# Filter taps on two row halves of TensorE, with the second filter layer on 128 partitions and a separate wait for the decay table

### Which function is being tuned?

```python
def hyena_filter(n, w1, b1, freq, w2, b2, w3):      # n = 256
    ...
    z = jnp.concatenate([t, jnp.cos(ang), -jnp.sin(ang)], axis=-1)      # 256 x 33
    fr = freq.astype(f32)
    hdn = jnp.sin(fr * (z @ w1.astype(f32) + b1.astype(f32)))           # 256 x 64
    hdn = jnp.sin(fr * (hdn @ w2.astype(f32) + b2.astype(f32)))         # 256 x 64
    h = (hdn @ w3.astype(f32)).reshape(n, 2, HY_WIDTH)                  # two sides of 1024
    ...
    h = h * jnp.exp(-t * jnp.abs(deltas))[:, None, :]
    two_sided = jnp.concatenate([h[:, 0], jnp.zeros((1, HY_WIDTH), f32), h[:0:-1, 1]], axis=0)
    return two_sided / jnp.sum(jnp.abs(two_sided), axis=0, keepdims=True)
```

### Which lines change?

The second filter layer is made on 128 partitions (the weights of layer 2 are loaded twice, side by side, and the 64 bias and frequency values are copied to partitions 64 to 127 by one more small load on ScalarE's queue). The third weight matrix is loaded in two halves, side 0 on partitions 0 to 63 and side 1 on partitions 64 to 127. Each tap product uses the 64 rows of its own side, and the pieces run in the order 0, 2, 1, 3, so that neighbours use different halves of the array's rows. The semaphore that counted the third matrix and the decay table together is split: the tap products wait for their weights, and the first multiplication on VectorE waits for the decay.

```diff
-        self.small_in, self.filter_in, self.dft_in = s("small_in"), s("filter_in"), s("dft_in")
+        self.small_in, self.w3_in, self.decay_in, self.dft_in = s("small_in"), s("w3_in"), s("decay_in"), s("dft_in")
...
-        self.hd = q[0:64, 2048:3072].rearrange("p (i n) -> p i n", i=4)
+        self.hd = q[:, 2048:3072].rearrange("p (i n) -> p i n", i=4)
...
-        self.zt, self.w1, self.w2 = q[0:33, 4096:4352], q[0:33, 4352:4416], q[0:64, 4416:4480]
+        self.zt, self.w1, self.w2 = q[0:33, 4096:4352], q[0:33, 4352:4416], q[0:64, 4416:4544]
...
-        self.w3, self.decay = room.qk[0:64, 0:2 * HY], room.qk[:, 2 * HY:4 * HY].rearrange("p (t d) -> p t d", t=2)
+        self.w3, self.decay = room.qk[:, 0:HY], room.qk[:, 2 * HY:4 * HY].rearrange("p (t d) -> p t d", t=2)
...
-        for dst, src in ((self.zt, a["z_t"]), (self.w1, a["e_filt_w1"][0]), (self.w2, a["e_filt_w2"][0])):
+        for dst, src in ((self.zt, a["z_t"]), (self.w1, a["e_filt_w1"][0]), (self.w2[:, 0:64], a["e_filt_w2"][0]), (self.w2[:, 64:P], a["e_filt_w2"][0])):
             eng.dma_start(dst, src).then_inc(self.small_in, 16)
...
-        eng.dma_start(self.w3, a["e_filt_w3"][0]).then_inc(self.filter_in, 16)
+        for side in range(2):
+            eng.dma_start(self.w3[64 * side:64 * side + 64, :], a["e_filt_w3"][0][:, side * HY:(side + 1) * HY]).then_inc(self.w3_in, 16)
...
-        eng.dma_start(self.decay, a["decay"].rearrange("(p t) n -> p t n", p=P)).then_inc(self.filter_in, 16)
+        eng.dma_start(self.decay, a["decay"].rearrange("(p t) n -> p t n", p=P)).then_inc(self.decay_in, 16)
...
-        pe.wait_ge(self.small_in, 48)
+        pe.wait_ge(self.small_in, 64)
...
-        nc.tensor.matmul(ps[0:64, 3, SEQ:2 * SEQ], self.w2, self.hd[:, 3, :], start=True, stop=True).then_inc(self.dense, 1)
+        nc.tensor.matmul(ps[:, 3, SEQ:2 * SEQ], self.w2, self.hd[0:64, 3, :], start=True, stop=True).then_inc(self.dense, 1)
...
-            yield n, n // 4, n % 4
+            yield n, n // 4, (0, 2, 1, 3)[n % 4]
...
-                pe.wait_ge(self.filter_in, 32)
+                pe.wait_ge(self.w3_in, 32)
             self.wait_bank(pe, 0, n)
-            self.core.nc.tensor.matmul(self.bank(0, n), self.hd[:, 3, t:SEQ:2], self.w3[:, side * HY + j * BANK:side * HY + (j + 1) * BANK],
+            rows = slice(64 * side, 64 * side + 64)
+            self.core.nc.tensor.matmul(self.bank(0, n), self.hd[rows, 3, t:SEQ:2], self.w3[rows, j * BANK:(j + 1) * BANK],
                                        start=True, stop=True).then_inc(self.dense, 1)
...
+            w = 64 * (i + 1)
+            hd = self.hd[0:w]
+            if i:
+                self.tail_there(dve)
-            link(dve, nc.vector.tensor_scalar(hd[:, 0, :], core.ps[0:64, 3, i * SEQ:(i + 1) * SEQ], core.col(f"f_b{i + 1}")[0:64],
-                                              core.col("f_fr")[0:64], ALU.add, ALU.mult))
+            link(dve, nc.vector.tensor_scalar(hd[:, 0, :], core.ps[0:w, 3, i * SEQ:(i + 1) * SEQ], core.col(f"f_b{i + 1}")[0:w],
+                                              core.col("f_fr")[0:w], ALU.add, ALU.mult))
...
+            if n == 0:
+                dve.wait_ge(self.decay_in, 16)
             dve.wait_ge(self.dense, n + 3)
...
+        at = COL_AT["f_b1"]
+        act.dma_start(core.cols[64:P, at:at + 3], a["cols"][0:64, at:at + 3]).then_inc(self.consts, 16)
...
+    filt.tail_there = lambda dve: dve.wait_ge(enter.consts, 48)
```

More of the change, by code:

```diff
@@ L846, in taps @@
                 pe.wait_ge(self.sined, 2)
-                pe.wait_ge(self.filter_in, 32)
+                pe.wait_ge(self.w3_in, 32)
             self.wait_bank(pe, 0, n)
-            self.core.nc.tensor.matmul(self.bank(0, n), self.hd[:, 3, t:SEQ:2], self.w3[:, side * HY + j * BANK:side * HY + (j + 1) * BANK],
+            rows = slice(64 * side, 64 * side + 64)
+            self.core.nc.tensor.matmul(self.bank(0, n), self.hd[rows, 3, t:SEQ:2], self.w3[rows, j * BANK:(j + 1) * BANK],
                                        start=True, stop=True).then_inc(self.dense, 1)
     def args(self, dve):
-        core, nc, hd, link = self.core, self.core.nc, self.hd, self.core.dve_chain
+        core, nc, link = self.core, self.core.nc, self.core.dve_chain
         TWO_PI_HI = float(np.float32(6.28125))
@@ L901, in sines @@
             act.wait_ge(self.arg_ready, i + 1)
-            self.core.nc.scalar.activation(self.hd[:, 3, :], self.hd[:, 2, :], ACT.Sin).then_inc(self.sined, 1)
+            w = 64 * (i + 1)
+            self.core.nc.scalar.activation(self.hd[0:w, 3, :], self.hd[0:w, 2, :], ACT.Sin).then_inc(self.sined, 1)
     def tap_outs(self, dve):
```

### Where does the old version spend its time?

How to read it: one execution, slowest core, us unless ns; L and a number is a source line. 1 busy time by engine, 2 the same in 40 slices (tenths; PEclk the granted TensorE clock), 3 DMA queues, 4 the chain that set the end, 5 groups by cost and what they waited for, 6 DMA issues and landing times. The chain is left out here.

```text
span 1803.7 us, 22788 instructions
## 1 busy us (share of the span) xinstructions
PE 1741.3 (97%) x8520; PEld 1395.5 (77%) x8520; DVE 1169.8 (65%) x2142; ACT 918.9 (51%) x1493; POOL 47.0 (3%) x67
## 2 busy tenths in 40 slices
PE   8999999999998999999999999999999999999998
PEld 3766788777786877778777777788887787778886
DVE  5663466598437456767866774778646866578744
ACT  4333454333336356655656556467535656547743
POOL 0100000000000010000100010000000002000000
PEclk9999999999999999999999999999999999999999
DMA  8655312121335335443544444555554444455562
GB/s 314 214 180 205 106 47 71 50 71 67 140 105 187 106 89 176 134 141 111 179 137 142 162 130 163 183 169 189 204 189 159 129 165 139 165 163 187 187 211 80
DMA packets 116164, 268.25 MB, mean 149 GB/s; under 512 B 5388, under 2 KB 9773, under 8 KB 115864
## 3 DMA queue, kind: packets, MB, share of 16 engines
q1 hardware_dynamic: 111384, 252.26, 42.1%
q0 software_dynamic: 3696, 11.98, 2.1%
q10 hardware_dynamic: 976, 2.57, 0.4%
HBM read 265.66 MB, written 1.13 MB: 148 GB/s over the span
## 5 line engine op out<-in xcount | busy, mean ns | idle before, releaser
L144 DVE TENSOR_TENSOR qw_rest<-weights,qw_lead 128x1024 fp32r<-128x1024 f32 (+2 forms) x428 | 516.3, 1212 | 393.4 <-ACT qw_lead L325 390.6
L325 ACT ACTIVATE qw_lead<-weights 128x1024 fp32r<-128x1024 f32 (+2 forms) x428 | 446.9, 1049 | 466.0 <-PE psum L171 430.9
L171 PE MATMUL psum<-qw_lead,b_h_pair 128*128 128x512 f32 (+1 forms) x960 | 320.5, 399 | 3.2 <-ACT b_gates L2826 1.4
L171 PEld LDWEIGHTS psum<-qw_lead,b_h_pair 128*128 128x128 f32 x960 | 181.0, 189 | 43.7 <-issue 3.7
L171 PE MATMUL psum<-qw_rest,b_h_pair 128*128 128x512 f32 (+1 forms) x480 | 186.5, 389 | 0.0
L164 PE MATMUL psum<-b_h_pair,qw_lead 128*128 128x512 f32 x512 | 178.4, 393 | 2.0 <-DVE b_h_pair L663 2.0
L171 PE MATMUL psum<-e_h_lead,qw_lead 128*128 128x512 f32 x320 | 141.1, 441 | 1.8 <-DVE e_qT L1450 1.4
L165 PE MATMUL psum<-b_h_pair,qw_rest 128*128 128x256 f32 x512 | 142.6, 279 | 0.0
L171 PE MATMUL psum<-e_h_lead,qw_rest 128*128 128x512 f32 x320 | 125.8, 393 | 0.0
L171 PE MATMUL psum<-e_h_rest,qw_lead 128*128 128x512 f32 x320 | 124.9, 390 | 0.0
L164 PEld LDWEIGHTS psum<-b_h_pair,qw_lead 128*128 128x128 f32 x512 | 95.9, 187 | 24.3 <-DVE b_h_pair L663 2.9
(11 more groups left out here) (481 smaller groups left out, 3029.1 us busy)
## 6 DMA issues: line engine op xcount, KB each, us to landing
weights<-in_w_in SPq DMA_DIRECT2D x48, 1024.0 KB, 5.0
weights<-in_o_w_in SPq DMA_DIRECT2D x32, 1024.0 KB, 5.3
weights<-in_w_mlp_up SPq DMA_DIRECT2D x32, 1024.0 KB, 5.4
weights<-in_w_mlp_down SPq DMA_DIRECT2D x32, 1024.0 KB, 4.8
weights<-in_e_w_in SPq DMA_DIRECT2D x26, 1024.0 KB, 4.9
weights<-in_w_mod SPq DMA_DIRECT2D x24, 1024.0 KB, 6.7
weights<-in_e_w_out SPq DMA_DIRECT2D x8, 1024.0 KB, 4.8
weights<-in_o_w_out SPq DMA_DIRECT2D x8, 1024.0 KB, 4.8
```

Of the source, the lines that this page charges most:

```text
L144: return eng.tensor_tensor(self.rest[at], src, self.lead[at].bitcast(F32), ALU.subtract)
L171: mm = nc.tensor.matmul(out, l, r, start=start and i == 0, stop=stop and i == 2)
L325: self.core.nc.scalar.activation(self.buf.lead[self.at(u)], self.raw(u), ACT.Copy).then_inc(self.lead_ready, 1)
```

### What were the times without the change?

| what | value |
|---|---|
| time, median of three runs | 1805.01 us (1804.17 to 1806.54) |
| the profiled execution's own time | 1805.85 us |
| its span in the profile | 1803.7 us |
| TensorE (PE) busy | 1741.3 us, 97% of the span |
| VectorE (DVE) busy | 1169.8 us, 65% |
| ScalarE (ACT) busy | 918.9 us, 51% |
| mean granted TensorE clock | 0.993 |

### What did the forecast say?

The prediction took the opening to be bound by the landing of `x`, behind weight blocks in a busy DMA queue, not by the filter. Its sum was 1805.0 - 0.3 + 0.3 = 1805.0 us, between 1802.0 and 1807.8 us.

### What happened to the run time?

The kernel needs nearly the same time, 0.15% more.

The changed kernel takes 1807.71 us (median of 20 runs, 1804.58 to 1810.28), the kernel before 1804.45 us (median of 20, 1803.83 to 1807.96). The ratio is 1.0015, with a 95% interval from 1.0008 to 1.0022: slower by about 2.7 us (3.3 us between the two medians), where no change was forecast.

A forecast was written before the change was run, and what follows sets the result against it.

The forecast's parts named there:

- a term of the sum: Opening, SyncE's loads ahead of `x`: two added loads, some 0.6 us issue time each, mostly hidden, perhaps 0.3 us not.
- The sum's other term: Behind 26 us: less pressure on TensorE was to gain 0.3 us.
- the shorter tap work ends in the wait for `x`: First 30 us: of perhaps 3 us gained in the filter's tap products and multiplications, almost nothing reaches the end.
- The way to lose that the prediction called the strongest: Opening: later issues push `x` by 1.2 us, a clock fall costs 2.5 us: 1808.7 us; slower by over 0.2%: chance 0.09.

### Why was the prediction wrong?

The forecast was 1805.0 us and no change; measured were 1807.71 us and a ratio of 1.0015 (1.0008 to 1.0022), some 2.7 us. The time lies inside the stated range, 1802.0 to 1807.8 us, at its upper end; what failed is that nothing would be lost.

**Main cause: the added loads hold up SyncE's list, `x` lands about 2.3 us later, and the first dense product follows it one to one.** The change adds one load of the small weights and one of the third matrix to SyncE's list ahead of the big transfers, and one tiny load on ScalarE's queue. In the seven profiles with all these loads SyncE issued the decay table, the first transfer of 1 MB, at 6.74 to 7.02 us, in the three without them at 5.45 to 5.46 us; and in all eleven profiles `x` landed 13.4 to 13.5 us after the decay table had landed. Over the three profiles without these loads `x` landed at 25.24 us on average (24.80 to 26.11), over the seven with all of them at 27.57 us (26.09 to 28.25). The kernel before with nothing but these loads had it at 27.53 us; its time, 1806.78 us (ratio 1.0007, 0.9998 to 1.0016), is not by itself clear of no change. Idle matrix products were then put ahead of the turn (four small matrix products that wait for VectorE) in both kernels, which kept TensorE's clock whole on the way from `x` to the first dense product. The changed one took 1806.07 us and the kernel before 1803.47 us; their ratios to the kernel before differ by 0.0013, or 2.3 us, with an interval from about 0.0001 to 0.0025 when the two intervals' half-widths are added in squares. The way from `x` to the first dense product was 27.46 us in both.

**The step that failed was a term of the sum.** The prediction put 0.3 us on the added loads: each was to take some 0.6 us of SyncE's issue time, "most of this is hidden behind the full DMA queue". None of that was hidden: the two loads took 0.63 and 0.65 us of SyncE's time, and the decay table was issued 1.28 us later (6.74 us in place of 5.46). The queue is not full there. The prediction's own row has the DMA engines busy without a break only from 4.5 us, and the added loads are issued by 4.1 us; nor is a busy engine at its full rate, for in the kernel before the engines moved 182 GB/s from 4.5 to 6 us and 392 GB/s from 12 us on. Between the two kernels with idle products the busy share of the first 6 us fell from 58% to 43%, and the rate from 6 to 9 us from 300 to 226 GB/s. From 12 us on both ran at 392 to 393 GB/s, so nothing was caught up.

The other 1.1 us of the 2.36 us between these two profiles is the decay table's own transfer, which landed 7.0 us after its issue and not 5.9. Whether the added loads cause this part is not shown: it took 5.9, 5.9 and 7.2 us without them and 5.9 to 8.1 us with all of them. It was luck of this kind that `x` landed at the same place in the first profiles of the two kernels: the changed one issued the decay table 1.29 us later, but had it in 5.9 us in place of 7.2. The sum's other term, 0.3 us gained by less pressure on TensorE behind 26 us, did not show: with the clock whole the way from `x` was the same in both.

**That the shorter tap work ends in the wait for `x` was right.** The first four tap products fell to 2.00 us (from 3.71 us with the clock whole, and from 5.13 us in the first profile, where it had fallen), a later pair from 1.99 to 1.14 us, and TensorE only waited longer for the turn (7.45 us for 2.44 in the first profiles). The Trainium skill, in "TensorEngine Tiling (Array Packing)", section "Theoretical Speedup", has up to a factor of 2 for a contraction of at most 64 rows; the trace has 1.75 for such a pair (1.99 to 1.14 us). The same page says under "PSUM Bottleneck" that tiling leaves the copy out of PSUM as it is, and the trace agrees: the first four multiplications on VectorE took 2.48 us in the changed kernel and 2.48 us in the kernel before with the idle products.

**The way to lose that the prediction called the strongest is close to what came.** It had the later issues push `x` by 1.2 us and a clock fall cost another 2.5 us, 1808.7 us in all, and stood for a loss of over 0.2%, with a chance of 0.09; the loss was 0.15%. Its first part is the main cause above. Its second, the clock, is a real loss, but mostly not the change's. When TensorE waits ahead of the turn, its granted clock falls to 0.50 (1.2 GHz) for the turn and the spectrum, and the way from `x` to the first dense product grows from 27.46 us to between 28.96 and 30.72 us. It fell in all three profiles of the changed kernel, but also in one of two of the kernel before, after only 3.64 us of waiting. Filling the wait with idle products gained 1.6 us by the ratios and 2.2 us between medians in the changed kernel (1.0012 to 1.0003, 1808.27 to 1806.07 us) and about as much in the kernel before (ratio 0.9990, 0.9981 to 0.9998, some 1.8 us). So the clock costs both kernels about 2 us; by the profiles it cost the changed one 2.4 us on average and the kernel before 1.4 us (2.9 us in one of two), but so few profiles settle nothing, and the times do not resolve the difference. The Trainium skill, in "TensorE: Matmul & The Clock Gate", section "Loop structure matters more than you think", warns that a long wait for a transfer ahead of products lets them run cold; here the wait was for VectorE's reduction, which stands behind the landing of `x`, and the trace agrees, with 1.09 us for the turn in place of 0.63.

**What stays open.** Which of the added loads costs most was not isolated: with the third matrix in one load `x` landed at 25.64 us, which points to its split, but that is one profile of a kernel whose products had changed too. Longer clock falls between 560 and 660 us were seen in four of the seven profiles with all the added loads (in one of them only near 640 us) and in none without them. In the three with both falls longer, the time from the first dense product to the end was 1.0 to 1.9 us above that of the first two profiles of the changed kernel; what sets these falls off, and how much of the 2.7 us they are, is open.

### What carries over to other kernels?

An extra small load is not cheap ahead of the point at which the DMA queue fills: there its issue time moved every later transfer, so read the DMA share and rate at the place where the load is issued before calling it hidden. Whether it would be free behind a full queue no run here tried. When an engine is sped up ahead of a fixed arrival, the gain is only idle time. And one profile of each kernel can mislead: here the landing of `x` varied by 1.1 to 2.0 us between executions of the same code, as much as the effect.

### What did the runs show of the hardware?

`x` landed 14.0 to 14.3 us after SyncE had begun to issue it in every profile, whether it was issued at 10.75 or at 14.14 us, so its issue time tells its landing. It also landed 13.4 to 13.5 us after the decay table had landed, in every profile; all that moved it had happened by then. A granted clock fall near 1558 us was in both profiles of the unaltered kernel before and in no other profile; between the first profiles of the two kernels it was worth 1.6 us (the changed kernel was 0.7 us behind before it and 0.9 us in front after it), and what sets it off is not known.
